# Moving the second modulation product of each differential-attention head behind the last turn of the probabilities

## What was changed

The second modulation product (`("m", 1)` of `FILL`) is no longer issued by TensorE in its place in the list, behind the projection of tile 5. It is issued inside a head after the six transposes of the fourth query tile and before the turn of tile 5, and in the share that is done before the loop, at the same place as before. VectorE and ScalarE keep their order. There are as many instructions as before.

```diff
@@ fill
                     project(h, b, u)
                 elif kind == "t":
                     turn_d(h, u)
-                else:
+                elif u == 0:
                     mod(h, u)
@@ head
                 if t + 1 < NT:
                     scores(h, b, t + 1)
                 elif ahead:
+                    mod(h + 1, 1)
                     turn_d(h + 1, NTA - 1)
                 pe.wait_ge(s("d_acopied"), NT * h + t + 1)
@@ before the loop over heads
         for step in range(NT):
             fill(0, 0, step)
+        mod(0, 1)
         turn_d(0, NTA - 1)
         first_scores(0, 0)
```

## What the kernel has to compute

```python
def modulation(cvec, w, b):
    m = jax.nn.silu(cvec) @ w + b                     # 1024 -> 6 * 1024
    return [t[:, None, :] for t in jnp.split(m, 6, axis=-1)]

def diff_attention(q, k, v, lam):                     # 8 heads, T = 512 queries, 768 keys
    s = jnp.einsum('bhaqd,bhakd->bhaqk', q, k).astype(jnp.float32) * (DIFF_D ** -0.5)
    p = jax.nn.softmax(s, axis=-1)
    a = p[:, :, 0] - lam * p[:, :, 1]
    return jnp.einsum('bhqk,bhkv->bhqv', a, v.astype(jnp.float32))

qd = axial_rope(diff_heads(dq), row, col)
kd = axial_rope(diff_heads(dk), row, col)
```

## The kernel as it stood

| | before |
|---|---|
| median of 3 runs | 2278.21 us (2274.13 to 2279.79) |
| the profiled execution's own time | 2276.06 us |
| its span in the trace | 2273.9 us |
| busy share PE / DVE / ACT / POOL | 87% / 60% / 26% / 36% |
| PE busy in 475 to 520 us (one differential head) | 42.14 of 45.00 us, granted clock 1.00 |
| PE idle until ScalarE's `dT` is there, 372 to 636 us | 11.8 us in 12 waits, longest 1.4 us |

### Profiler output for the unedited kernel

The page is one execution under the profiler, slowest core; times in us unless marked ns, Lnnn a source line. Parts: engine busy times, 40 slices in busy tenths (PEclk is TensorE's granted clock), DMA queues, the critical chain, the costliest instruction groups (busy, mean ns, idle before and its releaser), DMA issues.

```text
span 2273.9 us, 23894 instructions
## 1 busy us (share of the span) xinstructions
PE 1988.5 (87%) x8169; PEld 1229.9 (54%) x8169; DVE 1368.7 (60%) x3078; ACT 601.7 (26%) x1435; POOL 826.2 (36%) x586
## 2 busy tenths in 40 slices
PE   5999989999989899989798897898887887887886
PEld 3888878888879897544343343343333333333332
DVE  4422135545547542776867767777767777767766
ACT  4211123333333311332222122222222221212223
POOL 0432223113114231444444444444444344454442
PEclk8999999999989999999899999999999998999999
DMA  7111121221212132699999999999999999999997
GB/s 305 56 56 56 47 93 68 81 111 65 75 56 75 61 113 107 269 393 401 390 399 422 421 421 421 414 407 421 414 420 421 403 422 422 381 412 421 421 422 298
DMA packets 87748, 628.85 MB, mean 277 GB/s; under 512 B 9857, under 2 KB 11745, under 8 KB 13537
## 3 DMA queue, kind: packets, MB, share of 16 engines
q0 software_dynamic: 73728, 536.90, 57.2%
q1 hardware_dynamic: 13920, 90.71, 10.6%
HBM read 625.48 MB, written 2.10 MB: 276 GB/s over the span
## 4 chain that ended last, share of the span: by engine, by line
PE 56%; DMA 27%; DVE 11%; ACT 2%; issue 2%; DVEq 1%; POOL 0%; SPq 0%; ACTq 0%
PE ps L797 15%; DMA region_ab<-in_peer_uv,wring 10%; DMA work<-in_peer_uv,wring 9%; PE ps L424 9%; PE ps L431 8%; PE ps L433 8%; PE ps L432 8%; DMA wring<-in_peer_uv,wring 5%; PE ps L743 2%; PE ps L579 2%; DMA region_u<-in_peer_uv,wring 2%; DVE region_ab L1551 1%; DVE work L1551 1%; DMA region_u<-in_w_mod 1%; PE ps L609 1%
## 5 line engine op out<-in xcount | busy, mean ns | idle before, releaser
L1620 POOL DMA_INDIRECT work<-in_peer_uv,wring x188 | 215.6, 1147 | 316.1 <-PE ps L797 242.1
L1620 POOL DMA_INDIRECT region_ab<-in_peer_uv,wring x186 | 221.1, 1188 | 264.0 <-PE ps L797 246.7
L1551 DVE CUSTOM_DVE_ANT_0 work<-work,region_z 128x1024 f32<-128x1024 f32 x188 | 227.8, 1225 | 116.9 <-DMA work<-in_peer_uv,wring 110.2
L1551 DVE CUSTOM_DVE_ANT_0 region_ab<-region_ab,region_z 128x1024 f32<-128x1024 f32 x186 | 225.3, 1225 | 112.6 <-DMA region_ab<-in_peer_uv,wring 105.8
L827 ACT ACTIVATE wring<-wring 128x4 f32<-128x4 f32 (+2 forms) x162 | 33.6, 207 | 707.6 <-DVE wring L1551 707.2
L797 PE MATMUL ps<-work,wring 128*128 128x512 f32 x380 | 186.8, 640 | 38.3 <-ACT wring L827 38.3
L797 PE MATMUL ps<-region_ab,tables 128*128 128x512 f32 x380 | 184.0, 631 | 34.8 <-ACT tables L827 34.7
L797 PE MATMUL ps<-work,tables 128*128 128x512 f32 x372 | 183.5, 640 | 35.2 <-ACT tables L827 35.2
L797 PE MATMUL ps<-region_ab,wring 128*128 128x512 f32 x364 | 176.5, 633 | 31.0 <-ACT wring L827 31.0
L431 PE MATMUL ps<-w_slots,u_hi 128*128 128x256 f32 (+1 forms) x416 | 144.9, 348 | 16.8 <-DVE w_slots L1229 8.3
L1620 POOL DMA_INDIRECT wring<-in_peer_uv,wring x92 | 109.4, 1189 | 128.2 <-PE ps L797 120.5
(11 more groups left out here) (249 smaller groups left out, 3956.6 us busy)
## 6 DMA issues: line engine op xcount, KB each, us to landing
region_z<-in_w_mod SPq DMA_DIRECT2D x16, 1024.0 KB, 4.9
wring<-in_w_ret SPq DMA_DIRECT2D x8, 1024.0 KB, 7.4
region_ab<-in_w_branch SPq DMA_DIRECT2D x8, 1024.0 KB, 4.9
wring<-in_w_q SPq DMA_DIRECT2D x8, 1024.0 KB, 6.4
region_z<-in_w_gate SPq DMA_DIRECT2D x7, 1024.0 KB, 4.8
wring<-in_w_diff SPq DMA_DIRECT2D x4, 1536.0 KB, 8.0
tables<-in_w_diff SPq DMA_DIRECT2D x4, 1536.0 KB, 7.8
wring<-in_w_mod SPq DMA_DIRECT2D x2, 2048.0 KB, 15.2
```

The costliest lines, as they stand in the source:

```text
L1551: dve.tensor_tensor_reduce(rows, rows, f_sb[:, t, :], 1.0, 0.0, ALU.mult, ALU.add, dots[:, b, e:e + 1]).then_inc(s("dots_done"), 1)
L1620: pool.indirect_dma_start(out=slot[i % NSLOTS], out_offset=None, in_=peer_uv[:, :], in_offset=bass.IndirectOffsetOnAxis(ap=idxs[:, n % NT, ...
```

## A guess before measuring

TensorE at full granted clock was taken to set the pace in the differential heads, losing time only in short waits. Saving 0.36 plus perhaps 0.07 us a head, seven heads 2.5 to 3 us, gave 2275.5 us, range 2270 to 2281.

## On the chip

New time over old: 1.0015, so close to no change.

The changed kernel takes 2279.77 us (median of 20 runs, 2277.13 to 2286.5), the kernel before, run 20 times too, 2276.41 us (2271.96 to 2280.19). The ratio is 1.0015, 95% interval [1.0009, 1.0022]: 3.4 us slower, small but clear of the noise, and on the other side of the 2.5 to 3 us that were to be saved.

What follows compares the result with a forecast made beforehand.

Steps and rivals of the forecast that it cites:

- the 2.5 to 3 us that were to be saved: Over the seven differential heads: the forecast total saving from moving the second modulation product, about 0.12%.
- The wait in front of a head's last product, and the new one for the combination: At a head's end: TensorE's 0.79 us wait for ScalarE's copy goes; some 0.55 us waiting for VectorE comes before the turns.
- The saving of 0.36 to 0.43 us a head: At a head's end: final product starts at about 591.75 in place of 592.11, 0.36 us, plus perhaps 0.07 us.
- The shorter last product: Final product of a head: without a wait before it, takes 1.53 in place of 1.60 us, perhaps 0.07 us saved.
- What follows shifts as a whole: After the moved product: nothing is added and all later work moves earlier together, keeping the saving in each of seven heads.
- the held-up weight load: After the later modulation product: delays of some 1.3 us a head would give 9 us, 2287 us; held unlikely, microseconds of slack.

Runs made afterwards that it cites:

- run 20: Not a label but a count: the kernel before, unchanged, was measured 20 times, median 2276.41 us (2271.96 to 2280.19).
- five variants of loads and split: Against the kernel before: later loads, old order 1.0041; projection load first, new order 1.0045; split held, old order 1.0058, new order 1.0059; loads exchanged, new order 1.0051.

## Afterwards

### Why the prediction was wrong

**The wait in front of a head's last product, and the new one for the combination: right in kind.** The prediction said that TensorE's wait of 0.79 us for ScalarE's copy of the turned probabilities would go, and that a wait of some 0.55 us for VectorE's combined probabilities would come. Measured: the first is gone, the second is 0.61 us.

**The saving of 0.36 to 0.43 us a head: right in kind, too large.** Measured 0.26 us: the first scores of the next head begin 8.56 in place of 8.82 us after the third tile's product. The turns begin 0.14 us after the combination's end (0.04 was put in), the modulation product 0.78 us after the turns begin (0.71), and the last product 0.17 us after the last turn (0.13). The shorter last product, put in at 0.07 us, gave 0.10.

**"What follows shifts as a whole": this step failed.** The moved product ends later against everything else in the head, and its end is a signal: the SP queue, which issues its loads in order, waits for it before it asks for the next modulation weights and then for the projection weights of the head after the next. The prediction named the held-up weight load as the way to a slower kernel and put it aside because the loads have microseconds of slack. They have it for the matmuls that use the weights. But the projection weights' landing starts GpSimd's split of them into high and low parts, and that had no slack against VectorE.

**The main cause of the slower time:** the projection weights are asked for 0.73 in place of 2.44 us before a head's first scores, and GpSimd's split begins 7.22 in place of 5.67 us after them (one head of each kernel). So VectorE's add of the head's rotated tile 1, with both inputs in SBUF, stands longer behind GpSimd's subtraction, 3.14 to 3.62 in place of 1.93 to 2.32 us in heads 1 to 5. TensorE waits for what hangs on it (2.26 in place of 1.43 us for the turned probabilities in one head). Less the saving, that is 0.57 to 1.43 us a head where the prediction added nothing; in one head the wait was 2.41 us and the granted clock fell to 0.50 behind it, 1.57 us more. The kernel ended 3.4 us slower.

Three measurements carry this. With TensorE's order as before and only the loads as late as in the changed kernel, the add took 3.23 to 3.61 us in heads 1 to 5 and the kernel 1.0041 [1.0028, 1.0054] of the time of before. With GpSimd's split held until after that point, the add took 0.42 to 0.43 us in either order of TensorE, though the kernel got no faster (1.0058 and 1.0059), because the split then met the combination, 4.13 in place of 1.02 us. And with the new order and the two loads exchanged, heads whose split began 5.56 to 5.83 us after the first scores had adds of 2.02 to 2.32 us and took 43.4 to 43.7 us, 0.2 to 0.3 less than heads of before with adds of that length, while heads whose split began 4.94 to 5.20 us after them took over 48.

The Trainium skill, "SBUF — State Buffer", section "Who interferes with whom", states that a VectorE instruction with two SBUF inputs contends with a GpSimd instruction that reads SBUF, and that the one that comes second stands still until the first is done. The traces agree: the add's inputs lie in SBUF, and it took 0.42 us alone and up to 3.62 us beside a subtraction of GpSimd, while multiplications with one input in PSUM kept their 0.28 and 0.42 us beside it. In the other direction a cast of GpSimd that began 0.11 us after VectorE's combination took 2.23 in place of 1.47 us.

**The range and the chances.** The range, 2270 to 2281 us, and the chance of 0.90 for a time within 0.3% hold the measured 2279.77; the direction does not. That the range holds it is owed to its width: it reaches 5.5 us above the forecast of 2275.5, and the measured time lies 4.3 us above it. Part of it is luck of the starting point: the forecast starts from 2278.21 us, the median of three runs, where 20 runs of the kernel before give 2276.41; from there the same saving would have named some 2273.7 us, 6.1 below the measured time.

What stays open: the changed kernel's total is also shaped by where the clock falls. In the profiled executions there is one fall more among the heads (1.57 us) and one less at the end of the last head (1.44 us). Between 320 and 700 us of the traces every such fall begins in a TensorE wait of over 1 us or within 2 us behind one. But the length of the wait alone does not decide: in the changed kernel a wait of 2.74 us in head 1 had no fall behind it, and one of 2.41 us in head 5 had one. What decides was not tried.

### What to carry to other kernels

When an instruction is moved, list who waits for its end, and follow each on: a load with ample slack for its consumer can still start another engine's work, and that work may share something with the engine that the path runs through. An elementwise instruction whose length varies by several times between heads (0.42 to 3.62 us here) is a sign that it waits inside itself; find what runs beside it before costing anything behind it. Here a saving of a quarter of a microsecond a head was worth less than a shift of half a microsecond in when two such engines meet, so look at the meeting first.

### What was not expected of the hardware

- An outcome with two values: whether GpSimd's cast or VectorE's instruction began first, less than half a microsecond apart in the split's start, made a head of 43.4 to 43.7 or of 48.2 to 48.4 us. With the load asked for at the same place in five heads, the time it took to land (the split began 6.40 to 7.14 us after the request) chose between the two. A 128x1 instruction of VectorE (1.46 us in place of 0.22) is held as the wide ones are.
- All five variants of loads and split came out at 1.004 to 1.006 of the time of before: as whole kernels, an earlier, a later and a much later split were all worse than the one of the kernel before.
- A short idle time of TensorE can cost more than its own length: behind the wait of 2.41 us the granted clock fell to 0.50 for part of 6 us, and that head lost 1.57 us on top.
